# Rearranging the opening of a hybrid mixer and mixture-of-experts kernel: parameter loads, squares, first weight splits and the waits for h_lo

**Trace summary.** How to read it: one execution, slowest core, us unless ns; L and a number is a source line. 1 busy time by engine, 2 the same in 40 slices (tenths; PEclk the granted TensorE clock), 3 DMA queues, 4 the chain that set the end, 5 groups by cost and what they waited for, 6 DMA issues and landing times.

```text
span 823.4 us, 9755 instructions
## 1 busy us (share of the span) xinstructions
PE 774.8 (94%) x3515; PEld 646.1 (78%) x3515; DVE 570.3 (69%) x679; ACT 449.4 (55%) x534; POOL 45.5 (6%) x81
## 2 busy tenths in 40 slices
PE   3999999999999999999999969999999999999970
PEld 3888888888888888888888868788888888888850
DVE  5526456333569847398355555999999999999975
ACT  5321325232455444656133451888888888888842
POOL 4000100000000000000000003000000000000021
PEclk8899999999999999999999968999999999999995
DMA  9721699822331232413226107899999999999945
GB/s 314 254 64 65 230 353 303 301 103 85 120 103 52 87 116 79 154 51 133 87 91 252 52 0 275 324 417 416 411 418 405 417 419 418 413 418 377 377 156 205
DMA packets 51187, 191.71 MB, mean 233 GB/s; under 512 B 3529, under 2 KB 6209, under 8 KB 42705
## 3 DMA queue, kind: packets, MB, share of 16 engines
q1 hardware_dynamic: 43120, 148.65, 47.6%
q0 software_dynamic: 7936, 42.58, 14.2%
q10 hardware_dynamic: 96, 0.03, 0.0%
HBM read 176.56 MB, written 30.41 MB: 251 GB/s over the span
## 4 chain that ended last, share of the span: by engine, by line
PE 92%; DVE 3%; DMA 2%; issue 1%; ACT 1%; SPq 0%; POOL 0%; POOLq 0%; DVEq 0%
PE ps L1288 29%; PE ps L1289 29%; PE ps L1290 29%; PE ps L1449 2%; DMA raw<-in_w_in_dram 1%; PE ps L1333 1%; DVE w_lo L842 1%; PE ps L1440 1%; PE ps L1441 1%; PE ps L1457 1%; DMA raw<-expert_rows,pos_i 1%; DVE m L1267 0%; PE ps L1323 0%; DVE h_lo L891 0%; ACT w_hi L511 0%
## 5 line engine op out<-in xcount | busy, mean ns | idle before, releaser
L842 DVE TENSOR_TENSOR w_lo<-raw,w_hi 128x1024 fp32r<-128x1024 f32 (+1 forms) x275 | 328.6, 1220 | 188.3 <-ACT w_hi L511 181.0
L511 ACT ACTIVATE w_hi<-raw 128x1024 fp32r<-128x1024 f32 (+1 forms) x275 | 287.7, 1058 | 231.4 <-PE ps L1290 228.6
L1288 PE MATMUL ps<-w_hi,h_hi 128*128 128x512 f32 x448 | 178.1, 397 | 2.0 <-DVE h_lo L1167 1.4
L1288 PE MATMUL ps<-h_hi,w_hi 128*128 128x512 f32 x448 | 175.8, 392 | 2.7 <-DVE h_lo L891 2.7
L1289 PE MATMUL ps<-h_lo,w_hi 128*128 128x512 f32 x448 | 175.5, 392 | 0.0
L1290 PE MATMUL ps<-w_hi,h_lo 128*128 128x512 f32 x448 | 175.3, 391 | 0.0
L1290 PE MATMUL ps<-h_hi,w_lo 128*128 128x512 f32 x448 | 175.3, 391 | 0.0
L1289 PE MATMUL ps<-w_lo,h_hi 128*128 128x512 f32 x448 | 175.2, 391 | 0.0
L1288 PEld LDWEIGHTS ps<-h_hi,w_hi 128*128 128x128 f32 x448 | 84.8, 189 | 20.9 <-DVE h_lo L891 3.1
L1288 PEld LDWEIGHTS ps<-w_hi,h_hi 128*128 128x128 f32 x448 | 84.6, 189 | 19.1 <-DVE h_lo L1167 1.7
L1290 PEld LDWEIGHTS ps<-h_hi,w_lo 128*128 128x128 f32 x448 | 84.8, 189 | 17.8
(11 more groups left out here) (223 smaller groups left out, 588.4 us busy)
## 6 DMA issues: line engine op xcount, KB each, us to landing
raw<-in_moe_w_dram SPq DMA_DIRECT2D x96, 1024.0 KB, 7.9
raw<-in_w_in_dram SPq DMA_DIRECT2D x28, 1024.0 KB, 5.1
expert_rows<-tc POOLq DMA_DIRECT2D x15, 512.0 KB, 7.9
td<-spread_rows POOLq DMA_DIRECT2D x14, 512.0 KB, 8.0
raw<-in_w_b_out_dram SPq DMA_DIRECT2D x4, 1024.0 KB, 4.9
raw<-in_w_o_dram SPq DMA_DIRECT2D x4, 1024.0 KB, 5.4
m<-in_x_dram SPq DMA_DIRECT2D x4, 512.0 KB, 5.3
raw<-in_w_a_out_dram SPq DMA_DIRECT2D x2, 1024.0 KB, 25.3
```

Of the source, the lines that this page charges most:

```text
L511: nc.scalar.activation(w_hi[:, dst_slot, 0:cols_n, :], src, ACT.Copy).then_inc(hi_made, 1)
L842: V.tensor_tensor(w_lo[:, slot, 0:n, :], src, w_hi[:, slot, 0:n, :], SUB).then_inc(lo_made, 1)
L1288: T.matmul(o, a_hi, b_hi, start=start, stop=False)
```

**Old kernel.**

| quantity | before |
|---|---|
| median time of 3 runs | 824.58 us (823.35 to 825.05) |
| profiled execution: its time / its span | 824.98 us / 823.4 us |
| PE busy | 774.8 us (94%) |
| DVE busy | 570.3 us (69%) |
| ACT busy | 449.4 us (55%) |
| POOL busy | 45.5 us (6%) |
| share of PE in the chain that ended last | 92% |
| mean granted TensorE clock | 0.968 |

**Reference program.**

```python
def rmsnorm(x, g):
    xf = x.astype(jnp.float32)
    y = xf * lax.rsqrt(jnp.mean(xf * xf, axis=-1, keepdims=True) + EPS)
    return (y * g.astype(jnp.float32)).astype(x.dtype)

def mixer_sublayer(h, w_in, ...):
    z = h @ w_in                       # (512 x 1024) @ (1024 x 7168)
    a_b, a_c, a_x, b_x, b_y, c_u, g_a, g_b, g_c = jnp.split(z, SPLITS, axis=-1)
    ...                                # gated conv, RG-LRU and pooling branches, merged by gates
    return m @ w_o

def reference(x, ...):
    h = rmsnorm(x, norm1_g[0])
    x = x + mixer_sublayer(h, w_in[0], ...)
    h = rmsnorm(x, norm2_g[0])
    x = x + hier_moe(h, ...)           # router, 16 experts of width 512, top 2 of one group
    return rmsnorm(x, final_g)
```

**Change tried.** The eight parameter loads all go on ACT's queue, and SP no longer waits for them before its second weight chunk. ACT squares tiles 0, 2 and 3 and DVE tile 1. PE turns the parameter rows ahead of all of x, so that the last tile of x can be turned into bank 7 with the others. ACT and DVE split one sub of the weights instead of two ahead of h, and a further one behind it. The first job waits for `h_lo` piece by piece as it takes each bank over, in place of for four pieces. POOL's router loads are issued once all of `h_hi` is made.

```diff
--- before.py
+++ after.py
@@ -301,10 +301,6 @@
                     c = CHUNK_OF_JOB[j] + i
                     slot = c % RAW_SLOTS
                     free = chunk_end(c - RAW_SLOTS) if c >= RAW_SLOTS else None
-                    if c == 1:
-
-                        sp.wait_ge(s("rows_in"), 4 * 16)
-                        sp.wait_ge(s("more_rows_in"), 4 * 16)
                     dst = raw[:, slot, :, :]
                     if kind in ("lru_r0", "lru_r1"):
                         h = slice(4 * arg, 4 * arg + 4)
@@ -399,11 +395,6 @@
             pool.wait_ge(s("pool_step"), 1)
             nc.gpsimd.affine_select(out=ident[:, :], in_=ident[:, :], compare_op=ALU.not_equal, fill=1.0, base=0,
                                     pattern=[[-1, P]], channel_multiplier=1).then_inc(s("ident_made"), 1)
-            load_rows(pool, ROW_PARAMS[4:], "more_rows_in")
-            pool.dma_start(w_r[:, :, 0:NG], router_grp_w[0].rearrange("(p k) g -> p k g", k=KD)).then_inc(s("router_in"), 16)
-            pool.dma_start(w_r[:, :, NG:20], router_exp_w[0].rearrange("(p k) g -> p k g", k=KD)).then_inc(s("router_in"), 16)
-            pool.dma_start(b_r[:, 0:NG], router_grp_b.partition_broadcast(P)).then_inc(s("router_in"), 16)
-            pool.dma_start(b_r[:, NG:20], router_exp_b.partition_broadcast(P)).then_inc(s("router_in"), 16)
             nc.gpsimd.iota(slot_iota[:, :], pattern=[[1, P]], base=0, channel_multiplier=0,
                            allow_small_or_imprecise_dtypes=True).then_inc(s("iotas"), 1)
             nc.gpsimd.iota(rc[:, 0, :, :], pattern=[[0, TT], [1, NE]], base=-32, channel_multiplier=0,
@@ -427,6 +418,13 @@
                                     pattern=[[1, P]], channel_multiplier=-1).then_inc(s("iotas"), 1)
 
 
+
+
+            pool.wait_ge(s("h_hi"), KD)
+            pool.dma_start(w_r[:, :, 0:NG], router_grp_w[0].rearrange("(p k) g -> p k g", k=KD)).then_inc(s("router_in"), 16)
+            pool.dma_start(w_r[:, :, NG:20], router_exp_w[0].rearrange("(p k) g -> p k g", k=KD)).then_inc(s("router_in"), 16)
+            pool.dma_start(b_r[:, 0:NG], router_grp_b.partition_broadcast(P)).then_inc(s("router_in"), 16)
+            pool.dma_start(b_r[:, NG:20], router_exp_b.partition_broadcast(P)).then_inc(s("router_in"), 16)
 
             flat_x = x.rearrange("b t d -> (b t) d")
             pool.wait_ge(s("y_a"), 4)
@@ -543,17 +541,16 @@
 
             act.wait_ge(s("eps_made"), 1)
             nc.scalar.activation(stat[:, 5, 0:1], eps_col[:, :], ACT.Sqrt).then_inc(s("table_in"), 1)
-            load_rows(act, ROW_PARAMS[:4], "rows_in")
+            load_rows(act, ROW_PARAMS, "rows_in")
 
             for t in range(TT):
-                if t % 2 == 0:
+                if t != 1:
                     act.wait_ge(s(f"x_in{t}"), 16)
-                    nc.scalar.activation(flat["ta"][:, t // 2 * D:(t // 2 + 1) * D], m_rows[:, t, :],
+                    nc.scalar.activation((ta, None, tb, tc)[t][:, 0:2, :].rearrange("p a b -> p (a b)"), m_rows[:, t, :],
                                          ACT.Square, accum_out=stat[:, 0, t:t + 1]).then_inc(s(f"sq1_{t}"), 1)
                 act.wait_ge(s(f"sq1_{t}"), 1)
                 nc.scalar.activation(stat[:, 2, t:t + 1], stat[:, 0, t:t + 1], ACT.Sqrt, scale=1.0 / D,
                                      bias=eps_col[:, :]).then_inc(s("root1"), 1)
-            split_next()
             split_next()
             act.wait_ge(s("cols_made"), 1)
             for k in range(KD):
@@ -561,6 +558,7 @@
                     split_next()
                 act.wait_ge(s("x_turned"), k + 1)
                 nc.scalar.activation(h_hi[:, k, :], ps[:, k, :], ACT.Identity, scale=col("norm1_g", k)).then_inc(s("h_hi"), 1)
+            split_next()
 
             lam = cols[:, ROWS["lru_lambda"]:ROWS["lru_lambda"] + KD]
             nc.scalar.activation(c8[:, 0, :], lam, ACT.Abs).then_inc(s("abs_lam"), 1)
@@ -865,7 +863,7 @@
 
             def square(t):
                 dve.wait_ge(s(f"x_in{t}"), 16)
-                V.tensor_tensor_reduce(out=flat["tb"][:, t // 2 * D:(t // 2 + 1) * D], in0=m_rows[:, t, :], in1=m_rows[:, t, :],
+                V.tensor_tensor_reduce(out=flat["td"][:, 0:D], in0=m_rows[:, t, :], in1=m_rows[:, t, :],
                                        scale=1.0, scalar=0.0, op0=MUL, op1=ADD,
                                        accum_out=stat[:, 0, t:t + 1]).then_inc(s(f"sq1_{t}"), 1)
 
@@ -874,15 +872,13 @@
                 link(V.reciprocal(stat[:, 3, t:t + 1], stat[:, 2, t:t + 1]))
                 V.tensor_scalar(m_rows[:, t, :], m_rows[:, t, :], stat[:, 3, t:t + 1], None, MUL).then_inc(s("x_scaled"), 1)
 
+            square(1)
             scale(0)
-            square(1)
             scale(1)
             scale(2)
-            square(3)
-            scale(3)
-            split_next()
             dve.wait_ge(s("rows_turned"), 1)
             V.tensor_copy(cols[:, :], ps[:, 7, 0:NROWS]).then_inc(s("cols_made"), 1)
+            scale(3)
             split_next()
             for k in range(KD):
                 if k == 4 or k == 6:
@@ -1294,20 +1291,19 @@
                 return T.transpose(ps[:, k, t * P:(t + 1) * P], m_rows[:, t, k * P:(k + 1) * P], ident[:, :])
 
             pe.wait_ge(s("ident_made"), 1)
+            pe.wait_ge(s("rows_in"), 8 * 16)
+            T.transpose(ps[:, 7, 0:NROWS], rows[:, :], ident[0:NROWS, 0:NROWS]).then_inc(s("rows_turned"), 1)
             for t in range(TT):
                 if t == TT - 1:
-                    pe.wait_ge(s("rows_in"), 4 * 16)
-                    pe.wait_ge(s("more_rows_in"), 4 * 16)
-                    T.transpose(ps[:, 7, 0:NROWS], rows[:, :], ident[0:NROWS, 0:NROWS]).then_inc(s("rows_turned"), 1)
+
+                    pe.wait_ge(s("cols_made"), 1)
+                    for tt in range(TT - 1):
+                        turn_x(tt, KD - 1)
                 pe.wait_ge(s("x_scaled"), t + 1)
-                for k in range(KD - 1):
+                for k in range(KD if t == TT - 1 else KD - 1):
                     ins = turn_x(t, k)
                     if t == TT - 1:
                         ins.then_inc(s("x_turned"), 1)
-            pe.wait_ge(s("cols_made"), 1)
-            for t in range(TT):
-                ins = turn_x(t, KD - 1)
-            ins.then_inc(s("x_turned"), 1)
 
             def sub_ready(i):
                 pe.wait_ge(lo_made, i + 1)
@@ -1336,9 +1332,9 @@
             sub = [0]
             for j, (kind, arg, n) in enumerate(JOBS):
 
-                if j < 2:
-                    pe.wait_ge(s("h_lo"), 4 * j + 4)
-                else:
+                if j == 1:
+                    pe.wait_ge(s("h_lo"), KD)
+                elif j > 1:
                     if act_reads(j - 2):
                         pe.wait_ge(act_read, act_reads(j - 2))
                     if dve_reads(j - 2):
@@ -1410,6 +1406,9 @@
                         first, last = kk == 0, kk == 2 * n - 1
                         for q in range(4):
                             c = slice(q * P, (q + 1) * P)
+                            if j == 0 and kk < 2:
+
+                                pe.wait_ge(s("h_lo"), max(q, kk) + 1)
                             if kind == "w_o":
                                 ins = three(ps[:, bank(j, q), :], h_hi[:, kk, c], h_lo[:, kk, c],
                                             w_hi[:, slot, k, :], w_lo[:, slot, k, :], first, last)
```

**Effect.** Change in run time: -0.85%.

The changed kernel takes 816.65 us (median of 4 runs, 814.88 to 818.53) against 824.17 us before; the ratio is 0.9915, 95% interval 0.9895 to 0.9934, so it is faster by 7.5 us in the medians (between 5.4 and 8.7 us by the interval), and below the range of 818.3 to 822.8 that was forecast. The profiled execution took 815.79 us with a span of 814.3 us, 9.1 us less than the 823.4 us of the one before.

What follows compares the result with a forecast made beforehand. The chain from the inputs' arrival to PE's first product was taken as the bound: 1.13 us (second split), 1.99 (three h_lo pieces) and 1.15 (chunk 0 earlier) sum to 4.3 us, giving 820.4 us, range 818.3 to 822.8.

Steps and rivals of the forecast that it cites:

- the clock: First products in the opening: PE's clock at 0.50 from 20 to 24 us, 0.73 to 28; the forecast's stated doubt.
- as long after an earlier start: Opening clock: it rises about 6 us after the products begin, also when they begin earlier; the 4.3 us gain stays whole.
- at the same absolute time: Opening clock: it rises at the same time as before, so 4.3 us of work at half speed is worth some 2.3 us.
- the way to end slower: Opening: thinner, earlier transposes and separate waits keep PE's clock low 12 us more, costing about 6 us: 826.2 us; slower 0.02.
- the sum of 4.3 us: Opening up to PE's first product: 3.2 us from the second split and three h_lo pieces, plus 1.15 from chunk 0.
- The piecewise wait: Ahead of PE's first product: one h_lo piece (0.66 us) instead of four (2.65 us), removing 1.99 us.
- The chunk's earlier landing: DMA from 8 to 12 us: with router loads moved behind h_hi, chunk 0 lands 1.15 us earlier (0.45 MB at the missing 112 GB/s).
- the turned x would be ready before the chunk: Opening: scaling of x ends near 11.3 instead of 13.3 us, so turned x and columns precede chunk 0.
- The second weight split: Ahead of the first product: a second low part on DVE leaves the chain, removing 1.13 us.

**Why the prediction was wrong.**

**What the gain consists of.** The kernel became 7.5 us faster in the medians (5.4 to 8.7 us by the interval). The traces put 6.6 us of that into the opening: PE's first product comes 3.66 us earlier, and 2.9 us come from TensorE's clock, which was at half from 16 to 26 us before and stays full in the changed kernel. The kernel before, with nothing done but repeat turns of x in PE's idle time, kept the full clock: with its first product where it had been, a later point of the program came 2.8 us earlier, and its median fell by 2.2 us (0.5 to 3.5). These 2.9 us of clock, which the forecast did not have, are the main cause of the miss.

**The step that failed: the clock.** The prediction took it that the clock would still be at half for the first products. It weighed whether the clock rises as long after an earlier start, or at the same absolute time, or, as the way to end slower, stays low for longer because the turns of x get thinner; the sum of 4.3 us had no term for a clock that does not fall. But the fall belonged to how little PE had to do in the opening, and the change removes that. Before, PE turned x in pieces with waits between them until 14.3 us and waited 1.9 us for the copy of the columns; in this wait, near 16 us, the clock went down. It then turned for 1.1 us and waited 2.65 us for four pieces of h_lo. In the changed kernel the turns get denser, not thinner: PE turns x without a break from 9.2 to 15.3 us and then waits 0.95 us. With the parameter rows turned only ahead of the last tile of x, PE turned without a break from 8.1 to 14.2 us, waited 1.3 us, and the clock held too. With the wait for four pieces put back into the changed kernel, PE stood idle for 2.8 us, the clock fell to half for 3.4 us, and the kernel took 821.2 us, against 816.65; 3.2 us of that are the later start (1.2 of them a parameter row that landed later) and 1.3 us the clock.

The Trainium skill, page "TensorE: Matmul & The Clock Gate", section "HAM oscillation — how this bites in real kernels", says that waits for data between bursts of matmuls let the clock drop back, so that the next burst starts slow. The traces agree that idle time brings the fall: it came within a wait of 1.9 us (before) and within one of 2.8 us (the wait put back), and not with waits of 0.95 or 1.3 us ahead of the products. They don't give one length of wait as the bound: in the kernel before with PE's idle time filled, the clock held over a wait of 1.9 us, and with the router loads alone moved behind h_hi in the kernel before, it fell 0.7 us behind the last turn, after turns that came in pieces from 6.9 us on. That the earlier idle times count is likely by these two, and not shown by a run of its own.

**The piecewise wait: right.** Three of four h_lo pieces were to leave the path, 1.99 us. In the kernel before with that wait alone changed, the first product came at 18.19 instead of 19.94, 1.75 us earlier although chunk 0 was split 0.13 us later, and the time was 822.8 us against 824.5.

**The chunk's earlier landing: right in size, in part by luck, and not all of it was collected.** The prediction took the router loads to hold back chunk 0, the first weight chunk, by 1.15 us, worked out from the GB/s of the DMA engines, and chunk 0 was split from 12.38 instead of 13.64 us, 1.26 us earlier. But the change also lets the second chunk go at 3.4 us instead of 9.8, beside the first. With the router loads alone moved and the second chunk still held back, chunk 0 had landed by 11.97, at least 1.7 us earlier; no run separates the two. And the first product came at 16.28 and not at the 15.6 that the sum gives. The step that was wrong is that the turned x would be ready before the chunk: the changed kernel turns the parameter rows first, so PE waits for the last of them until 9.22 us and then works through all 32 turns of x at some 0.2 us each, and the first h_hi waits for PE until 14.66 and not for the chunk. With the rows turned late again the first product came at 15.57.

**The router loads weigh more than that sum says.** Moved alone in the kernel before, they brought the first product forward by 1.7 us, and the opening gained 2.6 us with the clock; the median went to 821.3 us from 824.5, though the ratio of the runs puts the gain at 2.1 us (0.7 to 3.5). Put back into the opening of the changed kernel (and there issued earlier than before the change) they delayed x, the rows and the chunk by 2.5 to 3.2 us and cost 3.3 us, by way of the last parameter row. They are 90 KB in all; from 8 to 12 us the DMA engines stayed full at 208 GB/s with them and at 391 without.

**The second weight split: its term can't be seen by itself.** No kernel was run that changes it alone. The start of 15.57 with the rows turned late is within 0.1 us of 19.94 - 1.13 (the second split) - 1.99 (three pieces of h_lo) - 1.26 (the chunk), so the three terms together are right. Elsewhere the prediction's figures are a little off: half of 4.3 us is 2.2 and not 2.3, and 824.6 - 4.3 is 820.3 and not 820.4. Neither matters to the outcome.

**What stays open.** 7.5 - 6.6 leaves 0.9 us in the median, which the interval of 5.4 to 8.7 us can't tell from nothing, and 2.5 us between the profiled executions (9.1 - 6.6). The latter lies behind the opening, again in the clock, where PE waits in the router's stage. The kernel before, by stage:

```profile
480.00:485.00 5.00, 5.00 (x26) 5.00 (x26) 3.41 (x5) 4.34 (x6) 0.00 (x0) 0.51 0.00 0
485.00:490.00 5.00, 3.34 (x16) 3.22 (x16) 1.60 (x11) 2.81 (x3) 0.00 (x0) 0.50 0.00 0
```

The changed kernel, shifted by the 6.6 to 7 us that it is ahead:

```profile
473.00:478.00 5.00, 4.64 (x40) 4.54 (x40) 4.11 (x8) 5.00 (x6) 0.00 (x0) 1.00 0.00 0
478.00:483.00 5.00, 0.22 (x8) 0.23 (x9) 4.23 (x22) 2.57 (x4) 0.00 (x0) 0.53 0.00 2
```

The same work runs at half clock in one and at full clock in the other. The matmul that ranks the tokens came at 493.3 and 482.8, so this stage gave 3.9 us more, of which 1.4 were lost again before the end, where the clock was at half for longer. The other traces say more of it. From the first product of the second convolution to that matmul, a stretch whose program none of the kernels changed, are 291.0 us before and 290.9 to 291.1 in the three kernels made from it (PE kept busy, wait by piece alone, router loads alone), 287.1 in the changed kernel and in the one with the rows turned late, and 289.6 and 289.5 in the other two made from the changed one (wait for four pieces, router loads early). So the gain in this stage came in both kernels that start their products early, and is hardly the luck of one execution; by what an earlier start brings it about is not shown. Each kernel's own runs scatter by 3.7 us (the changed one, 814.9 to 818.5) and 5 us (before, 820.3 to 825.4). In the ten runs of the kernel before with PE kept busy this scatter goes with the clock: the three with a mean granted clock of 0.976 or 0.977 took 818.9 to 820.8 us, the seven at 0.971 to 0.974 took 821.8 to 823.9.

**What to carry to other kernels.**

Idle time of TensorE ahead of a long run of products can cost twice: the wait, and the half clock in which the run begins; here the earlier start was worth 3.66 us and the clock 2.9 us. So when a change shortens such a wait, put both into the sum, and ask first whether the clock will still fall, and only then when it rises. And small transfers that are needed late don't belong among the first large ones: with 90 KB of them in flight the first weight chunk came at least 1.7 us later in one kernel and 2.9 us later in another.

**What was not expected of the hardware.**

- The granted clock reads 1.00 from the start of the record, but the first turns of x took 418 to 421 ns, as much as those at 16.2 us, where it reads 0.50, and those after some 5 us of turning 272 ns. The first stretch of a record doesn't show the true level; the durations of equal instructions do. The Trainium skill, page "TensorE: Matmul & The Clock Gate", section "What's actually happening", says that the slow level is the default and activity lifts it, which the durations bear out and the 1.00 does not.
- The later point of the program is 179.4 us behind the first product in each of the four kernels whose clock stayed full in the opening, whatever else differed. So the half clock's price in the opening can be read to a tenth of a microsecond from one trace: 2.9, 1.3, 2.5 and 2.0 us in the four others.
- The last of eight parameter rows, 4 KB, took 5.05 us to land in the changed kernel, 6.30 us in the one that differs only in PE's waits, and 8.16 us with the router loads beside it: small loads on a busy set of DMA engines have no fixed latency.
